# A four-layer decoder step on eight cores: dummy matmuls ahead of the work, a new place for the samples' rows and their pooling sums

## The chip, the cores and the metric

The kernel is one program that runs on all 8 cores of one Trainium2 chip. Each core works on its own prompt and 16 of the 128 samples, and the cores exchange nothing. The metric is device time in microseconds (us) of the slowest core. Inside a core five engines run side by side: TensorE (PE; its weight loads are shown as PEld), VectorE (DVE), ScalarE (ACT), GpSimd (POOL) and SyncE (SP). Each executes its own queue of instructions strictly in order; semaphores order the engines against each other. 16 DMA engines move the data, and here DMAs are issued from POOL's queue and from SP's.

## What is computed

```python
def trunk(x, ...):
    for i in range(4):
        h = rmsnorm(x, g_mix[i])
        if i % 3 == 0:   y = short_conv_mixer(h)      # layers 0 and 3
        elif i % 3 == 1: y = chunk_mlp_mixer(h)       # layer 1
        else:            y = pool_mixer(h)            # layer 2
        x = x + y
        h = rmsnorm(x, g_ffn[i])
        g, a = split(h @ w_up); x = x + (silu(conv3(g) + b) * a) @ w_down
    return rmsnorm(x, g_final)

def pool_mixer(h, prev, start_pos, w_group, scale):   # windows 2, 4, 8, 16
    xp = concatenate([prev, h], axis=1)               # 15 kept rows, then the new ones
    # per group of 256 channels: mean over the last `window` rows, minus h,
    # times a 256x256 matrix, times scale
```

The width is 1024 (8 tiles of 128 channels) and the inner width of the FFN is 2816 (22 tiles). A core has 2048 prompt positions and 16 samples of 8 new positions each. Activations are f32, matmul operands bf16.

## The kernel before

Channels lie on partitions, positions along the free axis. The positions are cut into lanes: lane 0 and lane 1 are 512 prompt positions each, lane 2 (t == 2) is the 128 sample positions. The program makes two passes over all weights: pass 0 computes prompt lanes 0 and 1 of the first half, pass 1 those of the second half and, beside them, lane 2. The weights come from HBM as a stream of 362 loads a pass (layer 0: loads 0 to 99, layer 1: 100 to 191, layer 2: 192 to 261, layer 3: 262 to 361), most of 8 tiles of 128x128, cast from f32 to bf16 on the way, into a ring WR of 208 tiles. POOL issues all loads, each after the last matmul that reads the room it overwrites; a load is waited for by number (`weights_landed`).

The order of all work is written out ahead of time by a planner, class Order. It is a list scheduler: each Piece has an engine, a planned cost `us`, a rank and a due load (`lands`: it may not start before that load has landed). `arrange` takes, whenever an engine is free in its plan, the waiting piece of the lowest rank, and so fixes the order of each engine's queue. On the chip the order stays as planned, and a piece that is not ready holds up all behind it. On PE `lane_rank` decides between the lanes: lane 0 first (rank 1) while it leads the last lane by less than LEAD = 118 tiles of the stream, lane 1 at rank 3, lane 2 at rank 2 where it lags by more than SLAG = 60 tiles or lies between the two places EARLY, and otherwise at rank 5, as filling; over the last REST = 176 tiles it has rank 6.

The places that the change and the prediction touch:

- The rows of lane 2 (`xin`, source xsT, SP's DMA at L1393) are due at loads 40 to 47. Behind them lie the squares (ACT L980), their sum (DVE L1137) and the two matmuls with ONES that sum over channels (`stat`, PE L870 and L872), which have rank 0.
- The prompt rows of pass 0 (source xT): SP issues the eight of lane 0, the vectors PV, and, once row 5 of lane 0 has landed, the eight of lane 1. The norm of lane 0 (DVE L1145) needs PV.
- GATES holds weight loads back in pass 0: a tuple is (load, row, lane). Before it is ((0, 1, 0), (3, 3, 1)): load 0 waits for row 1 of lane 0, load 3 for row 3 of lane 1.
- Layer 2 of lane 2: for each of the 8 channel tiles, ACT copies the kept rows into a slot G (`phin`, L1071), DVE makes the normed rows, one to four shifted sums and the difference (`pool`, L1169, L1174, L1177; 3, 4, 5 or 6 instructions with a semaphore between each two), ACT copies the new state out (`phout`, L1077), and PE multiplies (`cg`, L897). The slots G and T are three; heads of the convolutions of all lanes use the same three.
- `rst` (PE L908, L912): the small sums over channels in layer 2 of lanes 0 and 1.

## Time and profile before

| | |
|---|---|
| median of 3 runs | 2701.35 us (2700.0 to 2702.66) |
| the profiled execution | 2701.96 us |
| its span, slowest core (5) | 2700.3 us; all cores 2692.4 to 2700.3 |
| PE busy | 2661.1 us, 14858 matmuls |
| DVE busy | 1631.4 us |
| ACT busy | 1272.3 us |
| POOL busy | 390.3 us, of it 382.9 in issuing 724 weight loads |

The profile is of one execution, core 5. The span runs from the first to the last instruction; the time that is measured from outside is 1.66 us longer in this execution. Matmuls are pipelined: a busy PE may still be slower than it could be, when its clock is low or when each matmul waits a little. So beside busy time one compares the time of a run of matmuls with that of a like one elsewhere.

### The profile page before, as it was taken

To read this page: it belongs to the slowest core of one execution; us is meant where nothing else is said; L and a number is where in the kernel's file an instruction comes from. 1 tells how busy PE (TensorE), PEld (TensorE's weight loads), DVE (VectorE), ACT (ScalarE), POOL (GpSimd) and SP (SyncE) were. 2 spreads that over 40 slices of the span, in tenths; PEclk is the share of its full clock that TensorE was granted. 3 is DMA by queue.
4 is the path that set the end of the run, shared out by engine and by line. 5 is a ranking of instruction groups with operands and counts; after the bars stand their busy time and mean duration, and the time that the engine had idled before them with its cause. 6 is when DMAs were issued, how large, how long until landed. Compare 5 with 4: busy or idle time off the path is not lost.

```text
span 2700.3 us, 46390 instructions; the slowest of 8 cores (2692.4 to 2700.3 us)
## 1 busy us (share of the span) xinstructions
PE 2661.1 (99%) x14858; PEld 1307.4 (48%) x14858; DVE 1631.4 (60%) x2757; ACT 1272.3 (47%) x3183; POOL 390.3 (14%) x750
## 2 busy tenths in 40 slices
PE   7999999999999999999999999999999999999998
PEld 3444444444544444444455555555564455555555
DVE  6666356653775456655767644776559654567644
ACT  3365224653564224643346632456447653246642
POOL 3111111111011111112011111111120111111110
PEclk9999999999999999999999999999999999999999
DMA  9645445545355555556544444444462344443443
GB/s 186 98 71 74 72 70 83 78 73 74 54 85 74 76 79 74 83 75 111 140 59 76 69 65 77 90 67 71 66 106 53 54 65 78 68 71 63 75 66 99
DMA packets 118651, 214.07 MB, mean 79 GB/s; under 512 B 13200, under 2 KB 31888, under 8 KB 118416
## 3 DMA queue, kind: packets, MB, share of 16 engines
q0 software_dynamic: 104256, 185.64, 46.6%
q1 hardware_dynamic: 14160, 25.46, 2.8%
q8 instruction: 127, 2.08, 0.3%
q14 instruction: 108, 0.88, 0.1%
HBM read 384.36 MB, written 12.29 MB: 147 GB/s over the span
## 4 chain that ended last, share of the span: by engine, by line
PE 95%; DVE 2%; DMA 2%; issue 1%; ACT 0%; SPq 0%; POOL 0%; DVEq 0%; ACTq 0%; POOLq 0%
PE PS L853 61%; PE PS L864 30%; PE PS L879 2%; DMA WR<-wstream 1%; DMA X<-xT 1%; DVE H L1145 1%; PE PS L935 1%; PE PS L922 0%; PE PS L888 0%; PE PS L870 0%; PE PS L872 0%; DMA X<-xsT 0%; DVE T L1174 0%; DVE X L1220 0%; SPq L1393 0%
## 5 line engine op out<-in xcount | busy, mean ns | idle before, releaser
L853 PE MATMUL PS<-H,WR 128*128 128x512 bf16 (+1 forms) x9280 | 1767.5, 348 | 9.0 <-DVE H L1145 3.9
L853 PEld LDWEIGHTS PS<-H,WR 128*128 128x128 bf16 x9280 | 833.2, 98 | 893.8 <-issue 22.4
L864 PE MATMUL PS<-IN,WR 128*128 128x512 bf16 (+1 forms) x4448 | 866.4, 347 | 0.2 <-issue 0.2
L1323 POOL DMA_DIRECT2D WR<-wstream x724 | 382.9, 534 | 2232.6 <-PE PS L853 1457.9
L864 PEld LDWEIGHTS PS<-IN,WR 128*128 128x128 bf16 x4448 | 395.5, 98 | 405.1 <-issue 0.4
L1252 DVE SCALAR_TENSOR_TENSOR T<-G,PV,T 128x512 f32<-128x512 f32 (+1 forms) x520 | 346.6, 670 | 393.3 <-ACT T L1012 346.9
L1009 ACT COPY G<-PS 128x512 f32<-128x512 f32 (+1 forms) x440 | 231.0, 525 | 359.8 <-PE PS L853 357.7
L1256 DVE SCALAR_TENSOR_TENSOR T<-G,PV,T 128x512 f32<-128x512 f32 (+1 forms) x520 | 342.9, 668 | 27.6 <-DVE T L1252 0.9
L1017 ACT ACTIVATE T<-T 128x512 f32<-128x512 f32 (+1 forms) x440 | 243.2, 565 | 227.3 <-DVE T L1256 221.4
L1272 DVE TENSOR_TENSOR IN<-PS,T 128x512 bf16<-128x512 f32 (+1 forms) x440 | 263.5, 608 | 113.0 <-ACT T L1017 81.9
L980 ACT ACTIVATE SQ<-X 128x512 f32<-128x512 f32 (+2 forms) x266 | 148.4, 564 | 379.6 <-DVE X L1226 331.3
L1012 ACT ACTIVATE T<-PS,PV 128x512 f32<-128x512 f32 (+1 forms) x440 | 321.2, 730 | 0.0
L1226 DVE TENSOR_TENSOR X<-PS,X 128x512 f32<-128x512 f32 (+1 forms) x264 | 158.1, 604 | 257.9 <-PE PS L864 253.2
L1145 DVE SCALAR_TENSOR_TENSOR H<-X,PV,RS 128x512 bf16<-128x512 f32 (+1 forms) x264 | 155.7, 662 | 33.0 <-ACT RS L990 29.3
L1137 DVE TENSOR_TENSOR ACC<-ACC,SQ 128x512 f32<-128x512 f32 (+1 forms) x205 | 123.2, 601 | 75.8 <-ACT SQ L980 74.5
L1007 ACT COPY G<-HAL 128x2 f32<-128x2 f32 x352 | 65.8, 187 | 41.7 <-DVE IN L1272 30.1
L1039 ACT COPY HAL<-G 128x2 f32<-128x2 f32 x64 | 12.2, 191 | 142.6 <-DVE G L1234 142.6
L1032 ACT COPY T<-PS 128x512 f32<-128x512 f32 (+1 forms) x80 | 41.7, 521 | 79.7 <-PE PS L853 79.6
L1234 DVE TENSOR_TENSOR G<-PS,T 128x512 f32<-128x512 f32 x64 | 44.0, 689 | 51.9 <-PE PS L853 51.8
L879 PE MATMUL PS<-WR,H 128*128 128x512 bf16 x272 | 60.9, 379 | 1.1 <-DVE H L1145 1.1
L1011 ACT COPY HAL<-PS 128x2 f32<-128x2 f32 x352 | 58.7, 167 | 0.0
L980 ACT ACTIVATE H<-X 128x512 bf16<-128x512 f32 (+1 forms) x39 | 21.7, 556 | 72.5 <-DVE X L1226 66.4
(98 smaller groups left out, 782.0 us busy)
## 6 DMA issues: line engine op xcount, KB each, us to landing
WR<-wstream POOLq DMA_DIRECT2D x596, 256.0 KB, 4.3
WR<-wstream POOLq DMA_DIRECT2D x128, 224.0 KB, 3.7
yT<-X SPq DMA_DIRECT2D x32, 256.0 KB, 6.3
X<-xT SPq DMA_DIRECT2D x16, 256.0 KB, 8.4
IN<-xT SPq DMA_DIRECT2D x16, 256.0 KB, 7.6
STFS<-st_f SPq DMA_DIRECT2D x4, 352.0 KB, 5.0
o_fs<-STFS SPq DMA_DIRECT2D x4, 352.0 KB, 2.5
U<-st_p SPq DMA_DIRECT2D x1, 960.0 KB, 4.8
```

Of the source, the lines that this page charges most:

```text
L853: ins = e.matmul(bank_of(p, n), lhsT=wv[:, k, :], rhs=H[:, k, t0:t0 + n], start=k == 0, stop=k == KC - 1)
L864: ins = e.matmul(bank_of(d["first"], n), lhsT=wv[:, k - d["lo"], :], rhs=inner(d["pi"], d["i"], conv, t, k), start=k == 0, stop=k == d["nk ...
L980: e.activation(out=dst, in_=src, func=AF.Square).then_inc(S["sq"], 1)
L1009: e.copy(out=body, in_=src).then_inc(S["body"], 1)
L1012: e.activation(out=T[g][:, 0:n], in_=bank, func=AF.Identity, bias=pvc(PV_FB + i * 22 + m), scale=pvc(PV_FC + i * 66 + 44 + m)).then_inc(S[ ...
L1017: e.activation(out=T[g][:, 0:n], in_=T[g][:, 0:n], func=AF.Silu).then_inc(S["silu"], 1)
L1145: e.scalar_tensor_tensor(out=dst, in0=src, scalar=pvc(d["goff"] + c), in1=RS[:, t0:t0 + n], op0=ALU.mult, op1=ALU.mult).then_inc(S["nrm"], 1)
L1226: ins = e.tensor_tensor(out=x, in0=bank, in1=x, op=ALU.add)
L1252: e.scalar_tensor_tensor(out=ta, in0=g1, scalar=pvc(off + step), in1=ta, op0=ALU.mult, op1=ALU.add).then_inc(S["tap1"], 1)
L1256: e.scalar_tensor_tensor(out=ta, in0=g0, scalar=pvc(off), in1=ta, op0=ALU.mult, op1=ALU.add).then_inc(S["tap2"], 1)
L1272: e.tensor_tensor(out=INNER[t][:, d["m"], :], in0=bank_of(grp, n), in1=T[g][:, 0:n], op=ALU.mult).then_inc(S["mul"], 1)
L1323: e.dma_start(out=WR[:, lo:lo + a].rearrange("p (a b) -> p a b", a=2), in_=wstream[src:src + 128 * a].rearrange("(p a b) -> p a b", p=128, ...
```

## The change

1. 96 matmuls of ONES with ONES into the last PSUM bank stand ahead of everything on PE, behind the first memset of POOL.
2. The rows of lane 2 are due at loads 160 to 167 and no longer at 40 to 47.
3. GATES: load 0 waits for row 0 of lane 0, load 3 for row 0 of lane 1.
4. The pooling sums of lane 2 run on POOL, in one queue with the weight loads; where they stand among the loads comes from the planned times. The two three-operand instructions of a tile are two instructions each there, so a tile takes 5, 6, 7 or 8. The planned cost of a tile goes from 1.1, 1.5, 2.1, 2.8 us to 1.5, 2.1, 2.9, 3.8 us.
5. Planner: SLAG is 50; EARLY starts at the mixer of layer 1 ("bv") and no longer at its down projection; `rst` costs 0.10 and no longer 0.26. These move pieces of the order and change no instruction.

```diff
--- before.py
+++ after.py
@@ -40,16 +40,18 @@
 WIDE = ((0, 0), (0, 1), (1, 0), (1, 1))
 RING = 208
 LEAD = 118
-SLAG = 60
+SLAG = 50
 REST = 176
-EARLY = (("dn", 1), ("up", 2))
+EARLY_RANK = 2
+NWARM = 96
+EARLY = (("bv", 1), ("up", 2))
 NLOADSEM = 40
 NBANK = 8
 NSLOT = 3
 NSQ = 3
 CUTS = ((0, 8), (8, 15), (15, 22))
 INX0 = 3072
-GATES = ((0, 1, 0), (3, 3, 1))
+GATES = ((0, 0, 0), (3, 0, 1))
 
 
 def _kp(w, cols):
@@ -201,7 +203,7 @@
             if pi == 0 and t == 1:
                 before.append(self.by["xin", 0, 5, 0])
             if t == 2:
-                lands = 40 + c
+                lands = 160 + c
             src.append(self.add("xin", (pi, c, t), "sp", 0.45, after=before, rank=t, mb=self.wide(t, 0.262, 0.066), lands=lands,
                                 pi=pi, c=c, t=t))
             if pi > 0 and t == 1 and c == KC - 1:
@@ -260,8 +262,8 @@
                 load = self.by["pin", pi]
                 hin = self.act("phin", (pi, t, c), 0.3, 0.4, after=[load, rs], rank=2, takes="gt", signals=("phin",),
                                pi=pi, t=t, c=c)
-                us = (1.1, 1.5, 2.1, 2.8)[c // 2]
-                p = self.dve("pool", (pi, t, c), us, us + 0.1, after=[rs, hin], rank=6, signals=("nrm",), key3=key, pi=pi, t=t,
+                us = (1.5, 2.1, 2.9, 3.8)[c // 2]
+                p = self.add("pool", (pi, t, c), "pool", us, lag=us + 0.2, after=[rs, hin], rank=6, signals=("pld",), key3=key, pi=pi, t=t,
                              c=c, goff=goff)
                 self.act("phout", (pi, t, c), 0.3, 0.4, after=[p], rank=2, gives=(hin,), signals=("phout",), pi=pi, t=t, c=c)
             else:
@@ -403,7 +405,7 @@
             xb.append(self.dve("xb", (pi, t, c), 0.33, 0.42, after=[src[c]], rank=2, signals=("nrm",), c=c, t=t, pi=pi,
                                skey=src[c].key))
             first = rst[0] if rst else None
-            rst.append(self.add("rst", (pi, t, c), "pe", 0.26, lag=0.26 + PE_LAG, after=[q], behind=rst[-1:], rank=0,
+            rst.append(self.add("rst", (pi, t, c), "pe", 0.10, lag=0.10 + PE_LAG, after=[q], behind=rst[-1:], rank=0,
                                 takes=None if first else "ps", gives=(q,), signals=("grp",), c=c, t=t, pi=pi, slot=q,
                                 first=first))
         rr = self.act("rroot", (pi, t), 0.5, 0.6, after=[rst[-1]], rank=0, gives=(rst[0],), signals=("ln", "rroot"), t=t, pi=pi,
@@ -466,7 +468,8 @@
         self.load_rows = [[] for _ in range(self.nloads)]
         used_up = [None] * self.nloads
         nextload, dma_free = 0, 1.5
-        engines = {k: 0.0 for k in ("pe", "act", "dve", "sp")}
+        engines = {k: 0.0 for k in ("pe", "act", "dve", "sp", "pool")}
+        self.load_time = [0.0] * self.nloads
         table = "root"
         waiting = {k: [] for k in engines}
         self.order = {k: [] for k in engines}
@@ -512,6 +515,7 @@
                 self.load_rows[nextload] = gate(nextload)
                 if any(g.order is None or g.end > now + 1e-9 for g in self.load_rows[nextload]):
                     break
+                self.load_time[nextload] = now
                 begin = max(now + 1.0, dma_free)
                 dma_free = begin + self.loads[nextload % npass][3] * (0.215 if now < 70 else 0.19)
                 landed[nextload] = dma_free + 2.3
@@ -587,6 +591,8 @@
                         if q.left == 0:
                             waiting[q.eng].append(q)
         self.span = now
+        turns = [(t, 0, j) for j, t in enumerate(self.load_time)] + [(p.start, 1, p.order) for p in self.order["pool"]]
+        self.gpsimd = [("load", x) if kind == 0 else ("pool", self.order["pool"][x]) for t, kind, x in sorted(turns)]
         for eng, order in self.order.items():
             count = {}
             for p in order:
@@ -601,7 +607,9 @@
         if t == 2:
             if p.pos >= self.tiles_before[-1] - REST:
                 return 6
-            return 2 if p.pos < last_pos - SLAG or self.early[0] <= p.pos < self.early[1] else 5
+            if self.early[0] <= p.pos < self.early[1]:
+                return EARLY_RANK
+            return 2 if p.pos < last_pos - SLAG else 5
         return 3
 
     def count(self, ev, kind, *key):
@@ -776,6 +784,8 @@
             "phin",
             "phout",
             "pstep",
+            "pld",
+            "plast",
             "pst",
             "rroot",
             "zhi",
@@ -840,6 +850,9 @@
                 lo = O.at_tile[j] * 128
                 return WR[:, lo:lo + loads[j % npass][3] * 128]
 
+            w.wait_ge("const", 1)
+            for _ in range(NWARM):
+                e.matmul(PS[:, NBANK - 1, 0:128], lhsT=ONES[:, :], rhs=ONES[:, :], start=True, stop=True)
             for p in O.order["pe"]:
                 d, t = p.info, p.info["t"]
                 t0, n = LANES[t]
@@ -893,7 +906,7 @@
                     g, eh = c // 2, c % 2
                     wv = tiles(p.load[0]).rearrange("p (k n) -> p k n", k=4)
                     for ch in range(2):
-                        w.wait_ge("nrm", O.count("nrm", "pool", d["pi"], t, 2 * g + ch))
+                        w.wait_ge("pld", O.count("pld", "pool", d["pi"], t, 2 * g + ch))
                         ins = e.matmul(bank_of(p, n), lhsT=wv[:, 2 * (g % 2) + ch, eh * 128:(eh + 1) * 128],
                                        rhs=H[:, 2 * g + ch, t0:t0 + n], start=ch == 0, stop=ch == 1)
                     ins.then_inc(S["grp"], 1)
@@ -1073,7 +1086,7 @@
                 elif p.kind == "phout":
                     c = d["c"]
                     r = by[("phin",) + p.key].info["place"]
-                    w.wait_ge("nrm", O.count("nrm", "pool", *p.key))
+                    w.wait_ge("pld", O.count("pld", "pool", *p.key))
                     e.copy(out=STP[:, c, :].rearrange("p (s t) -> p s t", t=15),
                            in_=G[r][:, 0:368].rearrange("p (s t) -> p s t", s=NSEQ)[:, :, 8:23]).then_inc(S["phout"], 1)
                 elif p.kind == "rroot":
@@ -1108,13 +1121,7 @@
                 ins = e.tensor_scalar(out=CORR[:, g, :], in0=IOT[:, :], scalar1=-1.0 / WIN[g], scalar2=0.0, op0=ALU.add,
                                       op1=ALU.max)
             ins.then_inc(S["corr"], 1)
-            nstep = [0]
             split = False
-
-            def stepped(ins):
-                ins.then_inc(S["pstep"], 1)
-                nstep[0] += 1
-                w.wait_ge("pstep", nstep[0])
 
             for p in O.order["dve"]:
                 d = p.info
@@ -1156,26 +1163,6 @@
                     w.wait_ge("res", O.count("res", "res", *d["skey"]))
                     e.tensor_scalar(out=H[:, c, t0:t0 + n], in0=X[:, c, t0:t0 + n], scalar1=pvc(PV_GM + 16 + c),
                                     scalar2=None, op0=ALU.mult).then_inc(S["nrm"], 1)
-                elif p.kind == "pool":
-                    c = d["c"]
-                    g = c // 2
-                    r = by[("phin",) + p.key].info["place"]
-                    x, rs, h = X[:, c, t0:t0 + n], RS[:, t0:t0 + n], H[:, c, t0:t0 + n]
-                    hf = G[r][:, 0:368].rearrange("p (s t) -> p s t", s=NSEQ)
-                    sums = [T[r][:, 0:368].rearrange("p (s t) -> p s t", s=NSEQ),
-                            POOLW[:, :].rearrange("p (s t) -> p s t", s=NSEQ)]
-                    w.wait_ge("phin", O.count("phin", "phin", *p.key))
-                    w.wait_ge("rs", O.count("rs", "rsq", *d["key3"]))
-                    stepped(e.scalar_tensor_tensor(out=hf[:, :, 15:23], in0=sample(x), scalar=pvc(d["goff"] + c),
-                                                   in1=sample(rs), op0=ALU.mult, op1=ALU.mult))
-                    cur, sh = hf, 1
-                    for st in range(g + 1):
-                        dst, lo = sums[st % 2], 15 - WIN[g] + 2 * sh
-                        stepped(e.tensor_tensor(out=dst[:, :, lo:23], in0=cur[:, :, lo:23],
-                                                in1=cur[:, :, lo - sh:23 - sh], op=ALU.add))
-                        cur, sh = dst, 2 * sh
-                    e.scalar_tensor_tensor(out=sample(h), in0=cur[:, :, 15:23], scalar=1.0 / WIN[g], in1=hf[:, :, 15:23],
-                                           op0=ALU.mult, op1=ALU.subtract).then_inc(S["nrm"], 1)
                 elif p.kind == "zlo":
                     a, hh = d["a"], d["hh"]
                     k = 4 * WIDE.index((d["pi"], t)) + a
@@ -1201,8 +1188,10 @@
                 elif p.kind == "pst":
                     w.wait_ge("rroot", O.count("rroot", "rroot", d["pi"], t))
                     w.wait_ge("spadd", O.count("spadd", "spadd", d["pi"], t))
-                    stepped(e.tensor_tensor(out=SPILL[:, :, :], in0=X[:, :, t0 + 497:t0 + 512],
-                                            in1=RSL[:, 1:16].unsqueeze(1).to_broadcast([128, KC, 15]), op=ALU.mult))
+                    e.tensor_tensor(out=SPILL[:, :, :], in0=X[:, :, t0 + 497:t0 + 512],
+                                    in1=RSL[:, 1:16].unsqueeze(1).to_broadcast([128, KC, 15]),
+                                    op=ALU.mult).then_inc(S["plast"], 1)
+                    w.wait_ge("plast", 1)
                     e.tensor_tensor(out=SPILL[:, :, :], in0=SPILL[:, :, :],
                                     in1=PV[:, PV_GM + 16:PV_GM + 24].unsqueeze(2).to_broadcast([128, KC, 15]),
                                     op=ALU.mult).then_inc(S["pst"], 1)
@@ -1352,8 +1341,43 @@
             w.wait_ge("d_wm", 16)
             e.affine_select(out=WMT[:, :, :, :], in_=WMF[:, :, :, :], pattern=[[0, 2], [0, 4], [1, 128]],
                             compare_op=ALU.is_ge, fill=0.0, base=0, channel_multiplier=-1).then_inc(S["mixed"], 1)
-            for j in range(first, O.nloads):
-                load(j)
+            nstep = [0]
+
+            def stepped(ins):
+                ins.then_inc(S["pstep"], 1)
+                nstep[0] += 1
+                w.wait_ge("pstep", nstep[0])
+
+            def pool(p):
+                d, t = p.info, p.info["t"]
+                t0, n = LANES[t]
+                c = d["c"]
+                g = c // 2
+                r = by[("phin",) + p.key].info["place"]
+                x, rs, h = X[:, c, t0:t0 + n], RS[:, t0:t0 + n], H[:, c, t0:t0 + n]
+                hf = G[r][:, 0:368].rearrange("p (s t) -> p s t", s=NSEQ)
+                sums = [T[r][:, 0:368].rearrange("p (s t) -> p s t", s=NSEQ),
+                        POOLW[:, :].rearrange("p (s t) -> p s t", s=NSEQ)]
+                w.wait_ge("phin", O.count("phin", "phin", *p.key))
+                w.wait_ge("rs", O.count("rs", "rsq", *d["key3"]))
+                stepped(e.tensor_tensor(out=hf[:, :, 15:23], in0=sample(x), in1=sample(rs), op=ALU.mult))
+                stepped(e.tensor_scalar(out=hf[:, :, 15:23], in0=hf[:, :, 15:23], scalar1=pvc(d["goff"] + c), scalar2=None,
+                                        op0=ALU.mult))
+                cur, sh = hf, 1
+                for st in range(g + 1):
+                    dst, lo = sums[st % 2], 15 - WIN[g] + 2 * sh
+                    stepped(e.tensor_tensor(out=dst[:, :, lo:23], in0=cur[:, :, lo:23],
+                                            in1=cur[:, :, lo - sh:23 - sh], op=ALU.add))
+                    cur, sh = dst, 2 * sh
+                stepped(e.tensor_scalar(out=cur[:, :, 15:23], in0=cur[:, :, 15:23], scalar1=1.0 / WIN[g], scalar2=None,
+                                        op0=ALU.mult))
+                e.tensor_tensor(out=sample(h), in0=cur[:, :, 15:23], in1=hf[:, :, 15:23],
+                                op=ALU.subtract).then_inc(S["pld"], 1)
+            for what, x in O.gpsimd:
+                if what == "pool":
+                    pool(x)
+                elif x >= first:
+                    load(x)
 
         def sp_program(e):
             w = Waits(e, S)
```

## Rows read from the trace of the kernel before

**Rows 1.** First part of the page: busy us, share of the span, instructions.
```profile
PE 2661.1 (99%) x14858; PEld 1307.4 (48%) x14858; DVE 1631.4 (60%) x2757; ACT 1272.3 (47%) x3183; POOL 390.3 (14%) x750
```

**Rows 2.** Waits of PE, whole span: waiter, releaser, total us, times, longest.
```profile
PE PS L870 <- DVE H L1137: 19.3, 6, 12.9
```

**Rows 3.** Timeline (start us, us, instructions, idle before) at 130 and 2078 us.
```profile
130.07 0.26 PE L870 MATMUL PS<-H,ONES 128*128 128x128 bf16 x1 [3.81 <-DVE H L1137]
...
130.44 6.61 PE L853 MATMUL PS<-H,WR 128*128 128x512 bf16 x24
...
2077.83 5.34 PE L853 MATMUL PS<-H,WR 128*128 128x512 bf16 x24
```

**Rows 4.** Windows: us, PE, PEld, DVE, ACT, POOL, then granted clock, DMA share, GB/s.
```profile
27.40:39.40 12.00, 11.39 (x51) 4.78 (x52) 10.23 (x16) 4.38 (x12) 11.54 (x29) 1.00 1.03 156
...
110.00:140.00 30.00, 26.19 (x117) 11.50 (x116) 21.42 (x42) 14.52 (x37) 3.70 (x7) 0.94 0.47 75
```

**Rows 5.** Timeline of POOL: one weight load issue of each of two stretches.
```profile
118.17 0.53 POOL L1323 DMA_DIRECT2D WR<-wstream  x1 [1.20 <-PE PS L853]
...
519.91 0.53 POOL L1323 DMA_DIRECT2D WR<-wstream  x1 [2.93 <-PE PS L853]
```

**Rows 6.** Weight loads, issue to landing: L1323 at 98 to 130, DMA at 500 to 590 us.
```profile
DMA to landing us min/median/max: 3.7/5.6/6.7
...
WR<-wstream POOLq DMA_DIRECT2D x21, 256.0 KB, 3.7
```

**Rows 7.** Timeline of the start, 0 to 40 us.
```profile
5.01 1.73 POOL L1323 DMA_DIRECT2D WR<-wstream  x3 [3.41 <-DMA X<-xT]
...
16.47 5.39 DVE L1145 SCALAR_TENSOR_TENSOR H<-X,PV,RS 128x512 bf16<-128x512 f32 x8 [3.69 <-DMA PV<-pvec]
...
18.70 0.63 ACT L980 ACTIVATE ACC<-X 128x512 f32<-128x512 f32 x1 [2.56 <-DMA X<-xT]
...
21.41 12.13 POOL L1323 DMA_DIRECT2D WR<-wstream  x23 [14.67 <-DMA X<-xT]
...
22.82 0.15 PEld L853 LDWEIGHTS PS<-H,WR 128*128 128x128 bf16 x1 [0.28 <-issue]
...
23.24 0.15 PEld L853 LDWEIGHTS PS<-H,WR 128*128 128x128 bf16 x1 [0.28 <-issue]
...
27.40 0.38 PE L870 MATMUL PS<-H,ONES 128*128 128x512 bf16 x1 [0.68 <-DVE H L1137]
```

**Rows 8.** Windows of L1174, L1169 and L1177 alone, on DVE: us, busy (instructions).
```profile
2003.00:2046.00 43.00, 7.38 (x20) 1.00 0.75 115
...
2003.00:2046.00 43.00, 2.77 (x8) 1.00 0.75 115
...
2003.00:2046.00 43.00, 2.35 (x8) 1.00 0.75 115
```

**Rows 9.** Timeline of POOL's own instructions, 30 to 60 us.
```profile
36.28 1.12 POOL L1343 TENSOR_SCALAR_AFFINE_SELECT BAND<-BAND 128x143 bf16<-128x143 bf16 x4
...
37.53 1.84 POOL L1347 TENSOR_SCALAR_AFFINE_SELECT BAND<-BAND 128x143 bf16<-128x143 bf16 x4
...
39.34 0.27 POOL L1350 TENSOR_SCALAR_AFFINE_SELECT CORR<-CORR 128x64 f32<-128x64 f32 x1
...
58.04 1.09 POOL L1353 TENSOR_SCALAR_AFFINE_SELECT WMT<-U 128x1024 bf16<-128x1024 f32 x1 [18.44 <-DMA U<-mixw]
```

**Rows 10.** Timeline of the end of layer 2 in pass 1.
```profile
2045.30 0.29 DVE L1177 SCALAR_TENSOR_TENSOR H<-POOLW,G 128x128 bf16<-128x128 f32 x1
...
2054.88 0.61 PE L897 MATMUL PS<-H,WR 128*128 128x128 bf16 x8
...
2093.79 6.45 PE L853 MATMUL PS<-H,WR 128*128 128x512 bf16 x17 [3.67 <-DVE IN L1272]
...
2097.90 0.53 POOL L1323 DMA_DIRECT2D WR<-wstream  x1 [33.39 <-PE PS L853]
```

**Rows 11.** Windows as in rows 4, of the second half of layer 2.
```profile
2045.00:2080.00 35.00, 34.35 (x228) 19.17 (x227) 33.26 (x62) 30.38 (x66) 1.06 (x2) 1.00 0.16 44
```

## The prediction

> **What bounds the kernel now.** I read the page first. PE is busy 99% of the span [rows 1], and the page's chain of work that ended last is nearly all PE. So nearly all of the time is matmuls that every version must do; only what PE waits for, or does slowly, can be won or lost. An engine with much idle time (ACT, DVE, POOL) matters only where PE stands still for it. Next I read the waits of PE. One line holds most: the sums over channels, L870, waited 19.3 us in six places, 12.9 of them before the first matmul [rows 2]. Then the timeline around the other long waits. At 130.07 PE had stood 3.81 us for the last of lane 2's first sums, whose rows had come late [rows 3]. The third place is the end of layer 2 in pass 1: 3.67 us before 2093.79 [rows 10]. The reader should see three separate places, 130 us, the start, and 2000 to 2100 us, each with its own part of the change; elsewhere PE has only short gaps.
>
> **Part by part.**
>
> *Rows of lane 2 at loads 160 to 167.* What is removed: the idle 3.81 us, and what followed it. The 24 matmuls after it took 6.61 us, where 24 like ones take 5.34 [rows 3]: 1.27 us more, at the lower clock; the window that holds them shows a mean clock of 0.94 [rows 4]. The sum is 3.81 + 1.27 = 5.1 us. What is added: the same wait can come back later, since the same eight DMAs, eight squares and two matmuls now stand near load 167 in the same fixed way. At 118 us a load was issued 1.73 us after the one before (0.53 of issue and 1.20 idle), and loads landed after 5.6 us; at 520 us, where load 160 is issued by count, one comes every 3.46 us (0.53 + 2.93) and lands after 3.7 us [rows 5, 6]. The due load is thus there 1.9 us sooner against its issue, and PE has two prompt lanes of work. SP has nothing else queued between the row DMAs and pass 1, so nobody waits behind them. Bounds of what comes back: 0 and 3.8 us plus the clock's 1.3. I take 0, the end to which the rows at 520 us are nearer [rows 5, 6].
>
> *The 96 dummy matmuls.* They are 128 columns wide. At 22.82 and 23.24 us, before the clock rose, matmuls of 512 columns came 0.42 us apart [rows 7]; a quarter of that makes 96 x 0.105 = 10.1 us, at the high clock (5.34 / 24 / 4 = 0.056 us [rows 3]) 5.4 us. They begin after the first memset, about 1.3 us, so they end between 6.7 and 11.4 us, before the 12.9 us at which PE gets its first real work [rows 2]; they cost nothing. Gain: the slow spacing at 22.82 repeats about four times, 4 x 0.2 us, and the two sums before it are slower by 0.2 us. But PE then idles 1.5 to 6.2 us before 12.9 and again between the sums and 17.4, and an idle time of 3.81 us was enough to bring the lower clock at 130 us [rows 3, 4]. Bounds 0 and 1.0 us; I take 0.3, near the lower end.
>
> *Gates.* Loads 0 to 2 went out at 5.01 us, on row 1 of lane 0; now some 0.8 us sooner, on row 0. Load 3 and those behind it went out at 21.41, on row 3 of lane 1; row 0 of lane 1 was there at 18.70, 2.7 us sooner [rows 7]. But the DMA engines are full all that time (share 1.03 at 27 to 39 us [rows 4]), so sooner weights mean later rows and not more of both. PE idled 0.68 us before 27.40 for lane 1's sum [rows 7], and some 0.8 us in shorter gaps up to 39 us. Against it: DVE began the first norm only when PV had landed (idle 3.69 us, released by that DMA [rows 7]), and PV shares the engines with loads 0 to 2, so the first norm can move by those 0.8 us. The Trainium skill, page "DMA: Bandwidth & Descriptors", section "Queues, rings and completion order", says that each DMA engine takes turns between the queues that have work for it; by that alone PV and the rows would lose half of what the weights gain, some 0.4 us. Bounds: 0.8 lost to 1.5 won; I take 0.4 won.
>
> *Sums on POOL.* DVE loses 36 instructions of 7.38 + 2.77 + 2.35 = 12.5 us [rows 8]. POOL gets 2 x (5 + 6 + 7 + 8) = 52. What one costs there no row shows. Nearest rows: 64 elements 0.27 us, 1024 elements 1.09 us, so 0.21 us and 0.85 ns an element; at the dearest, 1.84 / 4 = 0.46 us for 143 elements, 3.2 ns each [rows 9]. The tiles have 8128 elements a partition in all 52. From one group to a dependent one POOL took 0.13 us (36.28 + 1.12 to 37.53 [rows 9]); I reckon 0.12. The low end is 8128 x 0.85 ns + 52 x 0.33 = 24.1 us, the high end 8128 x 3.2 ns + 52 x 0.12 = 32.2 us. Some ten load issues of 0.53 us fall in between: 5.3 us. The order was laid out for 2 x (1.5 + 2.1 + 2.9 + 3.8) + 8 x 0.2 = 22.2 us. So the last tile comes 7.2 to 15.3 us later than the order has it. What hides this: before, the last eight matmuls L897 stood 9.3 us behind the last sum (2045.59 to 2054.88) [rows 10], the first ones only about 2 us behind theirs. Queued behind a late sum: on POOL the weight loads, which do not matter here (POOL idled 33.39 us before 2097.90 [rows 10], so the ring is ahead of use); on ACT `phout`, which now waits for POOL and holds up the heads of all lanes; on PE L897. Bounds: 0 to 15 us lost. I take 2, since the cover is about as long as the lateness.
>
> *Planner.* SLAG and EARLY put lane 2 ahead of lane 1 in all of layer 1, so its layer 2 comes before the crowded part: from 2045 to 2080 DVE is busy 33.26 of 35 us [rows 11], and the 3.67 us wait at 2093.79 is for DVE, with 17 matmuls in 6.45 us behind it where 17 take 3.8: 3.67 + 2.6 = 6.3 us in all [rows 10]. Bounds: 6.3 won, or, if another such gap opens, as much lost. I take 2 won. `rst` and the rest change no instruction; nothing.
>
> **The sum**, against the profiled execution (2701.96 us; 0.61 above the median of the runs): 5.1 + 0.3 + 0.4 - 2 + 2 = 5.8 us off, 2696.2; against the median 2701.35 it is 2695.6.
>
> **The rivals.**
>
> 1. *POOL is late and PE stands for it* (slower). Place: L897 and `phout` in layer 2 of lane 2. For it: the high end above, order packed for 22.2 us, and the first matmuls with a cover of 2 us. Against it: the cover of 9.3 us at the end, and a lane that is ahead has more. Price: the upper bound of 15 us, of which 2 are in the sum: 2695.6 + 13 = 2708.6 us. PE must stand 13.2 us in all before the kernel is slower by over 0.2%; under that the case is one of no change. The Trainium skill, "GPSIMD Engine Reference", section "Performance versus the Vector engine", has such elementwise work run about twice as long as on VectorE. By that rule the busy time would be 25 us (an estimate), which speaks for this case; no trace here yet has such an instruction on POOL.
> 2. *Lane 2 is out of the way and the gap at 2094 closes.* For it: DVE is the full engine there, and is relieved. Against it: much of that load is lanes 0 and 1. It gives 6.3 - 2 = 4.3 us more and no loss at L897 (2): 2689.3.
> 3. *The wait of 130 us only moves* to about 550 us. For it: the order is as fixed as before. Against it: rows 5 and 6. It gives 5.1 back: 2700.7.
> 4. *The start gets longer*: PV and lane 1's rows land behind weights. 0.8 lost and 0.7 not won, and matmuls of lane 0 wait for loads that share with rows, about 1 us more: 2698.1.
>
> **How the numbers follow.** Chances: forecast 0.45, rival 1 0.17, rival 2 0.20, rival 3 0.10, rival 4 0.08. A measurement of this kernel can tell about 0.2%, 5.4 us, from no change: faster is below 2695.95, slower above 2706.75. The forecast's own range, 2692.5 to 2698.5, lies across that bound: 0.30 faster, 0.15 within. Rival 2 is all faster, rivals 3 and 4 within, rival 1 0.13 slower and 0.04 within. Together 0.50, 0.37, 0.13. The range, 2689.0 to 2705.5, takes in rivals 2, 3 and 4 and leaves out most of rival 1 and the tail of rival 2.
>
> **What would show it.** Right: no wait at L870 between 60 and 1200 us and a clock of 1.00 there (-5.1); the first sums at about 12.9 us as before, slow matmuls still near 22 us; lane 2's tiles on POOL 3.0 to 4.0 us each on average; a wait at L897 of 0 to 4 us. Wrong: a wait at L870 near 550 us (rival 3), the first norm after 16.9 us (rival 4), over 8 us at L897 or ACT idle as long at L1077 (rival 1), no gap after layer 2 of pass 1 (rival 2). The forecast falls too if the new order of lane 2 opens a gap at a place where none is now, which the trace of before can't show.

## The result and the profile after

The changed kernel takes 2710.98 us (median). The ratio to the kernel before is 1.0034, interval 1.0021 to 1.0047: slower by some 9 us, by the interval 6 to 13, where 2695.6 us and a small gain were forecast and 2705.5 was the end of the range. In some executions the cores of one die had a lower clock and took longer: medians here are over all executions, while ratios and ranges leave most of these out, and without them the changed kernel takes 2709.1 to 2712.6 us, median 2710.2.

The page of the changed kernel, slowest core 1, first part (busy time, share of the span, instructions of each engine):

```profile
PE 2668.8 (99%) x14954; PEld 1315.4 (49%) x14954; DVE 1628.0 (60%) x2721; ACT 1276.7 (47%) x3187; POOL 420.9 (16%) x802
```

Against [rows 1]: 96 matmuls more, 36 instructions of DVE fewer, 52 of POOL more and 30.6 us more busy time there. The busy shares of PE, DVE and ACT are as before, and tell nothing of the 9 us. The waits of PE over the whole span do (the line that waits, what it waits for, us in all, how many waits, the longest; six of the rows):

```profile
PE PS L921 <- ACT SQ L993: 9.5, 3, 5.4
PE PS L883 <- DVE H L1144: 6.4, 5, 4.4
PE PS L910 <- POOL H L1374: 4.1, 2, 3.5
PE PS L885 <- ACT H L993: 2.5, 2, 1.4
PE PS L866 <- DVE H L1152: 2.5, 1, 2.5
PE PS L866 <- DVE IN L1261: 1.8, 1, 1.8
```

(L883 and L885 are the sums of before's L870 and L872, L866 its L853, L877 its L864, L910 its L897, L921 its L908, L935 its L922, L1261 its L1272.) The wait of 19.3 us in [rows 2] is down to 6.4, since of the 12.9 before the first sum only 4.4 are left, behind the dummies, and the 3.81 at 130 us are gone. The wait of 3.67 us in [rows 10] is down to 1.8. The two rows that name L921 and L910 are new, 13.6 us in five waits, of which three are long. The timeline of PE shows where:

```profile
1976.20 3.40 PE L877 MATMUL PS<-IN,WR 128*128 128x512 bf16 x15
1985.01 0.25 PE L921 MATMUL PS<-ONES,SQ 128*128 128x1 bf16 x4 [5.41 <-ACT SQ L993]
...
2001.10 0.24 PE L921 MATMUL PS<-ONES,SQ 128*128 128x1 bf16 x4 [3.38 <-ACT SQ L993]
...
2006.79 0.50 PE L910 MATMUL PS<-H,WR 128*128 128x128 bf16 x3 [3.50 <-POOL H L1374]
```

L921 is `rst` of lane 1, a prompt lane that has nothing to do with the samples. It waits for squares on ACT. The waits of ACT at 1960 to 2015 us, and its timeline, say why they are late:

```profile
ACT U L1090 <- POOL H L1374: 28.4, 8, 6.3
```
```profile
1983.45 0.40 ACT L1090 COPY U<-G 128x240 f32<-128x240 f32 x1 [2.79 <-POOL H L1374]
1983.94 0.40 ACT L1084 COPY G<-U 128x240 f32<-128x240 f32 x1
1984.24 0.62 ACT L993 ACTIVATE SQ<-X 128x512 bf16<-128x512 f32 x1
```

L1090 is `phout`, the copy of a tile's new state, and waits for that tile's sum on POOL. The square of lane 1 at 1984.24 is queued behind it and starts as soon as it is through; PE has it at 1985.01. On POOL the sums run without a rest, here the first tile, a load issue behind it, and two instructions of the last tile:

```profile
1968.60 0.73 POOL L1363 TENSOR_TENSOR G<-X,RS 128x128 f32<-128x128 f32 x1
1969.51 0.61 POOL L1364 TENSOR_SCALAR G<-G,PV 128x128 f32<-128x128 f32 x1 [0.18 <-POOL G L1363]
1970.28 0.41 POOL L1369 TENSOR_TENSOR T<-G 128x128 f32<-128x128 f32 x1
1970.85 0.54 POOL L1372 TENSOR_SCALAR T<-T 128x128 f32<-128x128 f32 x1 [0.17 <-POOL T L1369]
1971.54 0.48 POOL L1374 TENSOR_TENSOR H<-T,G 128x128 bf16<-128x128 f32 x1
1972.04 0.62 POOL L1312 DMA_DIRECT2D WR<-wstream  x1
...
2001.98 0.78 POOL L1369 TENSOR_TENSOR T<-G 128x352 f32<-128x352 f32 x1
...
2006.17 0.48 POOL L1374 TENSOR_TENSOR H<-POOLW,G 128x128 bf16<-128x128 f32 x1
```

From 1968.60 to 2006.65 they take 38.05 us. How much of that POOL was busy, and how much of it in load issues (L1312), say two windows:

```profile
1968.59:2006.66 38.07, 30.78 (x56) 0.90 0.23 35
1968.59:2006.66 38.07, 2.45 (x4) 0.90 0.23 35
```

So the 52 instructions were busy for 28.3 us, the four loads for 2.5, and 7.3 us lay between instructions. The order was laid out for 20.8 us: `arrange` keeps POOL for the planned cost of each tile alone, so the eight tiles run from 1966.76 to 1987.56 in its plan, and the last pair of L910 stands at 1989.29, 1.7 us behind the last sum. The last tile is thus 17.3 us late against the plan, with 1.7 us of cover.

For an account of where time went I take, for each core with complete records, the starts of consecutive matmuls less their undisturbed distance (0.2158 us for 512 columns, as in 103.60 us for 480; 0.056 for 128) and add up what is left over in each stretch. The means over these cores, in us (dummies not counted, the start counts from 0):

| kernel | to 45 | 115-300 | 650-780 | 1700-1960 | 1960-2110 |
|---|---|---|---|---|---|
| before | 22.7 | 5.1 | 2.6 | -0.4 | 5.5 |
| changed | 23.1 | 0.0 | 1.0 | 1.8 | 18.8 |
| e1_true_costs | 23.0 | 0.0 | 0.9 | 1.3 | 3.6 |
| e2_sums_on_dve | 22.3 | 0.0 | 1.1 | 1.0 | 1.2 |
| e3_rows_only | 22.6 | 0.0 | 2.7 | -0.3 | 6.7 |
| e4_gates_only | 22.6 | 5.2 | 2.6 | -0.3 | 6.1 |
| e5_short_sums | 22.2 | 0.0 | 1.0 | 1.3 | 2.4 |
| e6_rst_only | 22.7 | 4.8 | 0.9 | -0.6 | 10.4 |
| e7_lane_only | 22.2 | 4.7 | 2.6 | 1.5 | 5.6 |
| e9_no_warm | 22.2 | 0.0 | 1.1 | 1.8 | 1.0 |
| e11_old_rst | 22.7 | 0.0 | 2.7 | 1.3 | 6.0 |

In the other stretches no kernel is more than 0.6 us from before. The change: -5.1 at 130 us, -1.6 in layer 2 of pass 0, +2.2 in layer 1 of pass 1, +13.3 in its layer 2, +0.4 at the start: +9.2 us, and 9 were measured. The window of 1960 to 2010 us shows a clock of 0.90, so part of the 13.3 us is slow matmuls after the waits. Within layer 2 the two ends differ: counted the same way, 1960 to 2010 us cost 17.6 us where before had 0.1, and 2010 to 2110 us 4.1 us less than before. So the late sums cost some 17 us. The window:

```profile
1960.00:2010.00 50.00, 36.41 (x193) 16.75 (x191) 13.27 (x29) 16.15 (x39) 32.98 (x60) 0.90 0.28 42
```

### The profile page after: what moved, and what is told of

Its sections match the earlier page's. It is cut to its first block, busy times and chain, and to the rows that moved or that the text cites. A ratio compares the mean times of both kernels' runs of the same rounds, so it can differ in the third digit from the quotient of the medians.

```text
span 2708.6 us, 46608 instructions; the slowest of 8 cores (2704.0 to 2708.6 us)
## 1 busy us (share of the span) xinstructions
PE 2668.8 (99%) x14954; PEld 1315.4 (49%) x14954; DVE 1628.0 (60%) x2721; ACT 1276.7 (47%) x3187; POOL 420.9 (16%) x802
## 4 chain that ended last, share of the span: by engine, by line
PE 95%; DMA 1%; DVE 1%; POOL 1%; issue 1%; ACT 1%; SPq 0%; DVEq 0%; POOLq 0%; ACTq 0%
PE PS L866 61%; PE PS L877 30%; PE PS L892 2%; DMA IN<-xT 1%; PE PS L948 0%; DMA WR<-wstream 0%; DVE H L1152 0%; PE PS L935 0%; DMA X<-xT 0%; PE PS L885 0%; PE PS L883 0%; SPq L1417 0%; PE PS L901 0%; POOL T L1369 0%; DVE ACC L1144 0%
## 5 line engine op out<-in xcount | busy, mean ns | idle before, releaser
L866 PE MATMUL PS<-H,WR 128*128 128x512 bf16 (+1 forms) x9280 | 1764.2, 347 | 7.5 <-DVE H L1152 2.5
L866 PEld LDWEIGHTS PS<-H,WR 128*128 128x128 bf16 x9280 | 831.5, 98 | 882.6 <-issue 15.9
L877 PE MATMUL PS<-IN,WR 128*128 128x512 bf16 (+1 forms) x4448 | 870.2, 347 | 0.2 <-DVE IN L1261 0.2
L1312 POOL DMA_DIRECT2D WR<-wstream x724 | 382.9, 534 | 2203.1 <-PE PS L866 1458.9
L877 PEld LDWEIGHTS PS<-IN,WR 128*128 128x128 bf16 x4448 | 398.4, 98 | 414.3 <-issue 4.1
L1261 DVE TENSOR_TENSOR IN<-PS,T 128x512 bf16<-128x512 f32 (+1 forms) x440 | 267.0, 609 | 147.9 <-ACT T L1030 120.8
```

The source lines that it names most:

```text
L866: ins = e.matmul(bank_of(p, n), lhsT=wv[:, k, :], rhs=H[:, k, t0:t0 + n], start=k == 0, stop=k == KC - 1)
L877: ins = e.matmul(bank_of(d["first"], n), lhsT=wv[:, k - d["lo"], :], rhs=inner(d["pi"], d["i"], conv, t, k), start=k == 0, stop=k == d["nk ...
L1261: e.tensor_tensor(out=INNER[t][:, d["m"], :], in0=bank_of(grp, n), in1=T[g][:, 0:n], op=ALU.mult).then_inc(S["mul"], 1)
L1312: e.dma_start(out=WR[:, lo:lo + a].rearrange("p (a b) -> p a b", a=2), in_=wstream[src:src + 128 * a].rearrange("(p a b) -> p a b", p=128, ...
```

## The experiments

**e1_true_costs.** Is it that POOL is slow, or that the order reckons with less?

```diff
-                us = (1.5, 2.1, 2.9, 3.8)[c // 2]
+                us = (3.7, 4.0, 4.9, 6.4)[c // 2]
```

> The changed kernel with one thing different: the planner reckons 3.7, 4.0, 4.9 and 6.4 us for a tile's sums on POOL, which is what its trace shows, and no longer 1.5, 2.1, 2.9 and 3.8. The sums stay on POOL. Theory A (PE stood because the order was packed for sums of half their length, and ACT and PE queue behind them): no wait over 1.5 us at L921 or L910 between 1960 and 2015 us, and some 13 to 16 us less than the changed kernel, 2695 to 2698 us. Theory B (POOL's sums take resources whatever the order, the three slots above all, so that PE starves beside them): the waits are spread and the kernel stays at 2705 to 2711 us.

Measured: 2693.98 us, ratio 0.9972 (0.9962 to 0.9983). The sums still take 41 us on POOL (1968.33 to 2009.37), and of the waits at L921 and L910 none is left. The waits of PE in this kernel, core 0, 1950 to 2110 us:

```profile
PE PS L866 <- DVE IN L1261: 2.0, 1, 2.0
PE PS L935 <- DVE IN L1170: 1.9, 2, 1.1
PE PS L883 <- DVE H L1144: 0.3, 1, 0.3
PE PS L866 <- issue: 0.2, 1, 0.2
```

Four numbers of a plan, and no instruction, are worth 16 us. Theory A holds; the gain of 16 us is the upper end of what it gave, and the time lies 1 us under its 2695.

**e2_sums_on_dve.** The sums back in DVE's queue, with `stepped` and the old planned costs.

```diff
-                us = (1.5, 2.1, 2.9, 3.8)[c // 2]
-                p = self.add("pool", (pi, t, c), "pool", us, lag=us + 0.2, after=[rs, hin], rank=6, signals=("pld",), ...
+                us = (1.1, 1.5, 2.1, 2.8)[c // 2]
+                p = self.dve("pool", (pi, t, c), us, us + 0.1, after=[rs, hin], rank=6, signals=("nrm",), ...
```

> The changed kernel with the sums back on DVE in their old form and at their old planned cost; all else of the change stays (dummy matmuls, rows at loads 160 to 167, gates, SLAG, EARLY, rst). Theory A (all of the loss beyond the start is the sums on POOL): 2695 to 2698 us, and no wait over 1.5 us of PE in layer 2 of lane 2. Rival (the new place of lane 2 ahead of lane 1 opens the gap, whoever makes the sums): PE still stands 5 us or more between 1960 and 2015 us, and the time stays over 2703 us.

Measured: 2691.77 us, ratio 0.9963 (0.9950 to 0.9976), its runs 2690.4 to 2692.4. That is below the expected 2695 to 2698, the best of all runs, and 2.2 us under e1, whose runs are 2693.0 to 2695.0: with a true plan POOL is the dearer place here, by some 2 us. The table puts the difference in layer 2 (1.2 against 3.6). The wait for DVE at the end of layer 2, which relief of DVE was to shorten, is 2.0 us here with the sums on DVE and 2.0 us in e1 with them on POOL. From the waits of this kernel's PE on core 0, whole span (L866 is the same line as in e1):

```profile
PE PS L866 <- DVE IN L1287: 2.0, 1, 2.0
PE PS L935 <- DVE IN L1196: 1.3, 2, 0.8
```

So the relief was worth nothing at that gap. The rival, which had PE stand 5 us or more whoever makes the sums, falls.

**e3_rows_only.**

```diff
-                lands = 40 + c
+                lands = 160 + c
```

> The kernel before with lane 2's rows due at loads 160 to 167 and nothing else. By the prediction's first term the wait of 3.81 us at 130 us and the 1.27 us of lower clock go, and nothing comes back near 550 us: 5.1 us less, 2696 to 2697 us. Rival (the wait only moves): a wait at L870 between 540 and 570 us of 2 us or more, and no gain.

Measured: median 2697.46 us. The ratio, 0.9995 (0.9974 to 1.0016), is too wide to decide; the eight lowest runs are 2696.1 to 2699.6, where those of before start at 2698.9 and centre on 2701.4. The profile decides: 5.1 us less lost at 115 to 300 us, and the waits of PE in this kernel, core 0, 60 to 1250 us, are these alone:

```profile
PE PS L922 <- DVE IN L1272: 1.4, 1, 1.4
PE PS L879 <- DVE H L1145: 1.1, 4, 0.3
PE PS L853 <- DVE H L1145: 1.1, 4, 0.3
PE PS L853 <- issue: 0.2, 1, 0.2
```

No L870 among them: the wait did not move, it went. Of the 5.1 us some 1.2 come back in layer 2 of pass 1 (6.7 against 5.5 in the table), a place that the prediction did not name.

**e4_gates_only.**

```diff
-GATES = ((0, 1, 0), (3, 3, 1))
+GATES = ((0, 0, 0), (3, 0, 1))
```

> The kernel before with the gates of the change and nothing else. The changed kernel's first real matmul on L866 began about 1 us later on the mean of the eight cores than L853 did before (17.8 against 16.8 us). Theory (the gates do it: the weights go out sooner and share the DMA engines with the rows of lane 0 and with PV): the mean start is 17.6 to 18.0 us here too, and the time is 0 to 2 us over before. Rival (the dummy matmuls do it, or the executions merely differ): the mean start is 16.6 to 17.0 us as before, and the time equals before.

Measured: ratio 1.0005 (0.9972 to 1.0038), its six lowest runs 2699.5 to 2701.9. The first matmul with weights starts at 17.3 us on the mean of the eight cores, between the two expectations; by the 81st all kernels are at 40.6 to 41.2 us (before 40.6, this 40.7, changed 41.2). Neither theory is borne out at its size. The kernels with 96 dummies and the new gates start at 17.4 to 17.9, those with neither at 16.8 to 17.0: some 0.7 us later, of which on the mean some 0.2 us are left at the 81st matmul. In one execution the cores themselves lie further apart (16.0 to 18.0 us before, 16.5 to 18.2 here), so the 0.5 us of the gates alone is not shown to be an effect.

**e5_short_sums.** The order of the changed kernel, with POOL's work cut to 3 or 4 instructions a tile; the windows' sums are left out, one short sum stands for them in tiles 4 to 7.

```diff
-                for st in range(g + 1):
-                    dst, lo = sums[st % 2], 15 - WIN[g] + 2 * sh
...
-                stepped(e.tensor_scalar(out=cur[:, :, 15:23], in0=cur[:, :, 15:23], scalar1=1.0 / WIN[g], ...
+                if g > 1:
+                    dst = sums[0]
+                    stepped(e.tensor_tensor(out=dst[:, :, 15:23], in0=cur[:, :, 15:23], in1=cur[:, :, 14:22], op=ALU.add))
+                    cur = dst
```

> The changed kernel with its order untouched, and shorter sums on POOL: a tile has 3 instructions (tiles 0 to 3) or 4 (tiles 4 to 7) and no longer 5 to 8, so the windows' sums are left out of the computation. By the changed kernel's trace eight tiles then take some 18 us and the loads between them 3, about the 22 us that the order was laid out for, where they took 38. Theory (PE stands because the sums outlast their place in the order): with the same order the waits at L921 and L910 between 1960 and 2015 us fall from 13.6 us to under 2, and the kernel takes 2693 to 2696 us. Rival (the order itself is bad there, or POOL and DVE disturb each other at the shared memory): 4 us or more of waits stay and the time is over 2700 us.

Measured: 2694.45 us, ratio 0.9972 (0.9960 to 0.9985), as the theory had it. On core 6, 1950 to 2020 us, PE's waits are one row, and ACT's at POOL fall from 28.4 to 9.4 us (waits of PE, then of ACT):

```profile
PE PS L921 <- ACT SQ L993: 0.7, 1, 0.7
```
```profile
ACT U L1090 <- POOL H L1372: 9.4, 6, 2.7
```

e1 changed the order and kept the work, this one kept the order and changed the work, and both give back the same 16 us. The loss is the difference of the two and neither of them alone.

**e6_rst_only.**

```diff
-            rst.append(self.add("rst", (pi, t, c), "pe", 0.26, lag=0.26 + PE_LAG, ...
+            rst.append(self.add("rst", (pi, t, c), "pe", 0.10, lag=0.10 + PE_LAG, ...
```

> The kernel before with the planned cost of rst at 0.10 in place of 0.26 and nothing else: no instruction differs, only the order. The prediction put this at nothing. In the changed kernel PE lost 1.6 us less than before between 650 and 780 us, layer 2 of pass 0, where no lane 2 runs, and rst is the only planned cost that differs there. Theory (it is this cost): 1.6 us less there, and perhaps some of the gap at 2090 us too; 2698 to 2700 us. Rival (it comes with the shift of everything by 5 us): no difference, 2701 us.

Measured: ratio 1.0006 (0.9996 to 1.0016), its eight lowest runs 2703.0 to 2704.4, no gain. The 1.7 us in pass 0 are there (2.6 to 0.9), but layer 2 of pass 1 goes from 5.5 to 10.4. The waits of PE in this kernel, core 0, 1950 to 2110 us:

```profile
PE PS L853 <- DVE IN L1272: 4.1, 1, 4.1
PE PS L853 <- DVE H L1145: 1.9, 3, 0.9
PE PS L908 <- ACT SQ L980: 0.9, 1, 0.9
```

The wait for DVE at the end of the layer is 4.1 us, where it was 3.67 [rows 10], and others at L853 come to 1.9. The theory was right on pass 0 and wrong on the sum; why the new order loses there is not shown.

**e7_lane_only.**

```diff
-SLAG = 60
+SLAG = 50
-EARLY = (("dn", 1), ("up", 2))
+EARLY = (("bv", 1), ("up", 2))
```

> The kernel before with SLAG 50 and EARLY from bv on and nothing else, sums on DVE, rows at load 40. The kernel with all of the change but the sums on POOL lost only 2.2 us from 1960 to 2110 us, where before lost 5.1. Theory (the new place of lane 2 shortens the gap at 2090 us, as the prediction had it): 2 to 4 us less there, 2697 to 2699 us. Rival (rst's cost does that): no difference from before, 2701 us, or longer.

Measured: ratio 1.0009 (0.9998 to 1.0020), its eight lowest runs 2702.7 to 2704.8. Layer 2 stays at 5.6 us, and layer 1 of pass 1 costs 1.9 more. The theory falls: the new place of lane 2 alone shortens no gap.

**e8_warm_long.** On e2: more dummies, so that the clock is high when real work begins.

```diff
-NWARM = 96
+NWARM = 160
+NWARM2 = 36
...
+                    if p.key == (0, "m0", 0):
+                        for _ in range(NWARM2):
+                            e.matmul(PS[:, NBANK - 1, 0:128], lhsT=ONES[:, :], rhs=ONES[:, :], start=True, stop=True)
```

> The changed kernel with the sums on DVE (2691.8 us), with 160 dummy matmuls at the start in place of 96, and 36 more behind the sums of lane 0's first norm, so that PE has hardly an idle time before its first real matmul near 17 us. In the changed kernel the clock rose at 6.0 us, fell at 12.8 and rose again at 26.5, so that the first real matmuls ran at the lower clock all the same. Theory (the 96 end too early to be of use, and a warm start is worth about 1 us): the clock is high at 20 to 25 us, the matmuls behind the eighth are 0.22 us apart, and the loss of PE up to 45 us falls by 0.5 to 1.2 us; 2690.5 to 2691.5. Rival (the start is bound by DVE and the DMAs): the clock is high, but the next sum waits for DVE as long more; no difference.

Measured: 2692.97 us, ratio 0.9968 (0.9954 to 0.9982), against 2691.77 of e2: no gain. The windows of the start, first of the changed kernel, then of this one (us, PE, PEld, DVE, ACT, POOL, granted clock, DMA share, GB/s):

```profile
12.00:17.00 5.00, 1.17 (x2) 0.21 (x2) 1.16 (x2) 1.85 (x3) 0.00 (x0) 0.58 1.00 181
17.00:27.00 10.00, 7.82 (x18) 2.17 (x19) 8.07 (x12) 5.31 (x10) 7.31 (x15) 0.53 1.07 264
```
```profile
12.00:17.00 5.00, 1.25 (x19) 0.97 (x18) 0.72 (x2) 1.26 (x2) 0.00 (x0) 0.98 1.01 204
17.00:27.00 10.00, 8.27 (x54) 5.30 (x54) 7.55 (x12) 5.68 (x11) 6.40 (x13) 0.84 1.02 250
```

96 dummies leave the clock low in both windows; with the longer run it is up to 0.98 and 0.84. The timeline of this core, 2, shows where the gain goes:

```profile
24.68 3.83 PE L867 MATMUL PS<-H,WR 128*128 128x512 bf16 x16 [0.28 <-DVE H L1162]
29.67 0.38 PE L884 MATMUL PS<-H,ONES 128*128 128x512 bf16 x1 [1.16 <-DVE H L1154]
```

The matmuls are mostly 0.22 us apart now, and the next sum waits 1.16 us for DVE in place of 0.68 [rows 7]. That much speaks for the rival. But only cores 0, 2 and 7 had the high clock there; on the other five, matmuls behind the eighth still came 0.43 us apart, and on the three the first matmul with weights came at 18.8 to 20.5 us, right behind the last dummy (16.2 to 19.0 on the cores of e2). The loss up to 45 us, counted as in the table, is 22.5 beside 22.3 of e2. So these dummies gave nothing; that a high clock on every core could give nothing is not shown.

**e9_no_warm.** On e2, without dummies and with the old gates.

```diff
-NWARM = 96
-GATES = ((0, 0, 0), (3, 0, 1))
+NWARM = 0
+GATES = ((0, 1, 0), (3, 3, 1))
```

> The changed kernel with the sums on DVE (2691.8 us), without the 96 dummy matmuls and with the gates of before: what is left of the change is the rows at load 160, rst, SLAG and EARLY. Theory (dummy matmuls and gates are worth nothing): 2690.5 to 2693 us, and the loss of PE up to 45 us within 0.5 us of the 22.3 us there. The prediction had 0.7 us for the two together, which would make it 2692.5. Rival (they cost, as the start of the changed kernel's profile seemed to say): 1 us less, about 2690.8.

Measured: ratio 0.9965 (0.9952 to 0.9978), runs 2692.0 to 2693.4 beside 2690.4 to 2692.4 of e2; loss to 45 us 22.2 beside 22.3. The two parts are worth between nothing and 1.2 us, less than these runs can tell.

**e10_copy_on_pool.** Is it ACT in the middle that does the harm?

```diff
+                w.wait_ge("pld", O.count("pld", "pool", *p.key))
+                e.tensor_copy(out=STP[:, c, :].rearrange("p (s t) -> p s t", t=15),
+                              in_=hf[:, :, 8:23]).then_inc(S["phout"], 1)
...
-                    w.wait_ge("pld", O.count("pld", "pool", *p.key))
-                    e.copy(out=STP[:, c, :].rearrange("p (s t) -> p s t", t=15), ...
```

> The changed kernel (2710.2 us), order untouched, in which POOL itself copies a tile's new state out behind its sum, so that ACT no longer waits for POOL (28.4 us at L1090). POOL's own chain gets eight copies longer, some 4 us. Theory (two of the three long waits, at L921 for ACT's squares, are ACT held up by the copies; PE itself waits for POOL only at L910): the waits at L921 go from 9.5 us to under 1.5, and what PE stands in all falls by less than that, as L910 then waits for the last tile, which is 16 us late and now 20: PE still stands 8 to 14 us, 2704 to 2711 us. Rival (ACT's place in the middle makes the loss): the waits of PE between 1960 and 2020 us fall under 5 us and the kernel takes under 2701 us.

There is no ratio; its lowest execution took 2714.9 us, above the expected 2704 to 2711, and cores 0 to 3 of the profiled one had spans of 2708.0 to 2713.8 us. The waits of PE, then the first row of ACT's, core 3, 1950 to 2030 us:

```profile
PE PS L910 <- POOL H L1372: 9.1, 3, 6.8
PE PS L921 <- ACT SQ L993: 7.0, 2, 6.3
```
```profile
ACT G L1084 <- POOL U L1375: 18.5, 5, 4.0
```

PE stands 16.1 us in place of 13.6, more than the 8 to 14 of the theory. The theory was right that the loss stays, and that L910 takes over (9.1 for 4.1). It was wrong that L921 would be free: ACT no longer waits to copy out, and so waits to copy in (L1084, `phin`), as POOL still holds the slot. Whoever makes the copy, ACT's queue is tied to POOL's.

**e11_old_rst.** On e2.

```diff
-            rst.append(self.add("rst", (pi, t, c), "pe", 0.10, lag=0.10 + PE_LAG, ...
+            rst.append(self.add("rst", (pi, t, c), "pe", 0.26, lag=0.26 + PE_LAG, ...
```

> The changed kernel with the sums on DVE (2691.8 us) and the planned cost of rst back at 0.26; no instruction differs. Alone on the kernel before, the cost of 0.10 took 1.7 us off layer 2 of pass 0 and put 4.2 us on layer 2 of pass 1; SLAG and EARLY alone gave nothing either. Theory (the two work together, each order is its own draw): 1.6 us more in pass 0, and 2060 to 2110 us back at 4 us or more from 2.0: 2694 to 2697 us. Rival (rst is harmful or of no use once lane 2 is ahead): 2690 to 2693 us.

Measured: its five lowest runs 2698.4 to 2701.0, ratio 0.9989 (0.9978 to 1.0000): some 7 us over e2, more than expected, for one planned cost. The table has 1.6 us of it in pass 0 and 4.8 in layer 2 of pass 1. So with lane 2 ahead (and the rows late) the cost of 0.10 is worth 7 us, and on the kernel before (e6) it costs some 2.

## Why the prediction was wrong, step by step

- *Rows of lane 2, 5.1 us*: right. 5.1 us less in e3 and in the changed kernel, and nothing came back near 550 us.
- *Dummies and gates, 0.7 us*: not there. Of the dummies the cost of nothing held, and the clock behind them was low again (0.58 at 12 to 17 us). The longer run of dummies (e8) gave nothing either; where it did bring the high clock, part of it went into a longer wait for DVE. With the gates alone (e4) the first matmul with weights came 0.5 us later on the mean, less than the cores differ. That this would come by PV is not borne out: before and in e4 only 2 of the 8 cores began their first norm on PV.
- *Sums on POOL, 2 us*: the step that failed. Wrong above all was the cover. I took 9.3 us from where L897 stood behind the last sum in the order of before, and wrote that the cover was about as long as the lateness. But the change lays out a new order, in which the last pair of L910 stands 1.7 us behind the last sum and, through ACT, `rst` of lane 1 stands where the plan put it. With PE standing 13.6 us and slow matmuls after it, 1960 to 2010 us cost 17 us more than before. In the same order with short sums (e5) and in an order with true costs (e1) the waits and all of that are gone.
- *The lateness*, put at 7.2 to 15.3 us, was 17.3. Three terms were off, and two of them nearly cancelled. The sums without loads took 35.6 us, above the high end of 32.2; four loads fell in between and not ten, 2.5 us and not 5.3. That the whole, 38.05 us, lies so near the high end of 37.5 is luck in part. And the plan has 20.8 us and not 22.2, since it spends no 0.2 us between tiles.
- This is rival 1, with its mechanism and nearly its price (15 us; 17 measured there), save that two of the three long waits came at L921 and not at L897. I gave it 0.17, and cut the range at 2705.5, below its 2708.6. The upper end of the price should have been the likelier one, and the plan of the changed kernel, which the planner lays out without a chip, would have shown the cover.
- The Trainium skill, "GPSIMD Engine Reference", section "Performance versus the Vector engine", has elementwise work there at about half of VectorE's speed. The rows bear it out in part: 0.41 us for a sum of 128 elements (0.29 on DVE), 0.78 and 1.05 for the two of 352 (0.53), so mostly 1.4 to 1.5 times and once twice. That rule gave rival 1 its estimate of 25 us of busy time, and 28.3 were measured, where DVE had 12.5 [rows 8]. The rows give two more reasons for that: 52 instructions in place of 36, and some 0.15 us between each two.
- *Relief of DVE, and lane 2 ahead of lane 1, 2 us won*: half right. The gap at 2094 did shrink (5.9 to some 3.2 us from 2060 to 2110), but e2 has 2.0 there with the sums on DVE, so the relief is not the cause, and e7 has 5.7 with the lanes' new order alone. It takes both SLAG with EARLY and the new cost of `rst` (e11, without the latter, has 5.3 there). And the lanes' order cost 2 us in layer 1, which I had not put down.
- *`rst`, nothing*: wrong. It changes no instruction, and moved the kernel by 2 us one way (e6) and 7 the other (e11). A planned cost is a change like any other.

## What to carry to other kernels

Where the order of instructions is fixed ahead, work that moves to another engine has to be planned at what it takes there: e1 and e5 give back the same 16 us, by a true plan and by work that fits the plan. Cover that was read from the old order can't be used for a change that makes a new one: read it from the plan of the new order. Where that has next to none, the lateness against the plan is the price, and each queue that waits for the slow engine passes it on to work that has nothing to do with it. And take the parts of a bundle apart: with the sums left on DVE all the rest of the change runs in 2691.8 us, 9.8 under the kernel before, while the whole bundle is 9 over it.

## What the runs showed of the hardware

- On POOL an instruction with one tensor and a scalar operand took 0.54 to 0.61 us for 128 elements (twice 0.74 and 0.80), more than the 0.41 to 0.48 us of one with two tensors. The first instruction of all took 0.73. Between dependent instructions mostly 0.15 to 0.18 us passed.
- A load issue between two sums took 0.61 to 0.62 us on POOL, where one among others takes 0.53 [rows 5].
- PE's clock was low again at the first real matmul in spite of 7.7 us of dummy matmuls that ended 4.44 us before the first sum (0.59 us for it, where the same sum at 29.35 us takes 0.38):

```profile
1.40 7.70 PE L855 MATMUL PS<-ONES 128*128 128x128 bf16 x96 [1.40 <-POOL EPSB L1318]
13.54 0.59 PE L883 MATMUL PS<-H,ONES 128*128 128x512 bf16 x1 [4.44 <-DVE H L1144]
...
29.35 0.38 PE L883 MATMUL PS<-H,ONES 128*128 128x512 bf16 x1 [0.68 <-DVE H L1144]
```
